# The first value groups of a decoder layer in quarters, with another order of the first loads

## The edit

The step list is reordered: each of the first tiles is normalised and evicted before the next. Value groups 0, 1 and 2 become one step (VS), in which TensorE runs them as quarters of four matmuls, one quarter per weight tile, in three banks. The six later groups' transposes of the next tile stand between the second and the third quarter. VectorE evicts the nine x tiles in two halves with a semaphore each. Dummy matmuls into an idle bank are added. SyncE no longer holds x tile 2, and the GpSimd queue holds the fourth weight tile until x tile 2 is in.

```diff
--- before.py
+++ after.py
@@ -158,17 +158,21 @@
             after(max(n + 5, u_from), "PU", h)
         put("PF", h, i)
 
-    put("NA", 0)
-    put("NA", 1)
-    put("NT", 0)
-    for j in range(9):
+    for j in range(3):
+        put("NA", j)
+        put("NT", j)
+    put("VS")
+    put("NA", 3)
+    for j in range(3):
+        put("V", 0, j)
+    put("NT", 3)
+    put("NA", 4)
+    for j in range(3, 9):
+        put("V", 0, j)
+        put("NA", j + 2)
         put("NT", j + 1)
-        put("NA", 2 if j == 0 else j + 3)
-        put("V", 0, j)
-        if j == 0:
-            put("NA", 3)
-        if j == 8:
-            put("I")
+    put("I")
+    put("NA", 11)
 
 
     nt = 10
@@ -432,8 +436,10 @@
     for i in range(len(dense)):
         if trio <= i < duo or i >= late:
             bank_of.append((i - (trio if i < duo else late)) % 3)
+        elif i == 2:
+            bank_of.append(3)
         else:
-            bank_of.append((i - (0 if i < trio else duo)) % 2)
+            bank_of.append((i - (0 if i < 2 else 1 if i < trio else duo)) % 2)
         bank_prev.append(had.get(bank_of[i]))
         had[bank_of[i]] = i
 
@@ -533,14 +539,16 @@
         pu = st.enter_context(nc.psum_tensor("pu", [P, 4, P], F32))[:]
         pos = st.enter_context(nc.psum_tensor("pos", [P, 4, P], F32))[:]
         po = st.enter_context(nc.psum_tensor("po", [P, 4, P], F32))[:]
-        for i in range(3):
+        for i in range(2):
             st.enter_context(nc.psum_tensor("over%d" % i, [P, 512], F32))
+        idle = st.enter_context(nc.psum_tensor("idle", [P, 512], F32))[:]
         pss = st.enter_context(nc.psum_tensor("pss", [P, 512], F32))[:]
     with contextlib.ExitStack() as st:
         st1 = st.enter_context(nc.psum_tensor("st1", [P, 512], F32))[:]
         st2 = st.enter_context(nc.psum_tensor("st2", [P, 512], F32))[:]
         sxp = st.enter_context(nc.psum_tensor("sxp", [P, 8, P], BF16))[:]
         dps.append(st.enter_context(nc.psum_tensor("dps2", [P, 512], F32))[:])
+        dps.append(pss)
         for i in range(2):
             st.enter_context(nc.psum_tensor("over%d" % (3 + i), [P, 512], F32))
         ssc = st.enter_context(nc.psum_tensor("ssc", [P, 512], F32))[:]
@@ -558,7 +566,7 @@
         cvb = st.enter_context(nc.psum_tensor("cvb", [P, 512], F32))[:]
 
     x_in = [S("x_in%d" % i) for i in range(3)]
-    n_act, nx_dve, ne_dve, nt_pe = S("n_act"), S("nx_dve"), S("ne_dve"), S("nt_pe")
+    nh_dve, n_act, nx_dve, ne_dve, nt_pe = S("nh_dve"), S("n_act"), S("nx_dve"), S("ne_dve"), S("nt_pe")
     d_pe, v_act, pv_act, f_act, q_dve, pf_act, g_act, g_dve, go_dve = S("d_pe"), S("v_act"), S("pv_act"), S("f_act"), S("q_dve"), S("pf_act"), S("g_act"), S("g_dve"), S("go_dve")
     c_dve, e_act, ec_act, k_dve, t_pe, t_dve = S("c_dve"), S("e_act"), S("ec_act"), S("k_dve"), S("t_pe"), S("t_dve")
     pc_dve, pw_act, pk_dve, pt_pe, pt_dve, pu_pe, pu_act = S("pc_dve"), S("pw_act"), S("pk_dve"), S("pt_pe"), S("pt_dve"), S("pu_pe"), S("pu_act")
@@ -687,21 +695,63 @@
 
         hv = lambda hh: slice(hh * P, (hh + 1) * P)
 
+        def warm(n):
+
+            for _ in range(n):
+                e.matmul(out=idle[:, 0:P], lhsT=zero_bf, rhs=ones_bf, start=True, stop=True)
+
+        def turn(i):
+            e.wait_ge(nx_dve, i + 1)
+            if i >= 2:
+                e.wait_ge(ne_dve, i - 1)
+            for k in range(KC):
+                ins = e.transpose(out=tp[i % 2][:, k, :], in_=xn[i % 3][:, k * P:(k + 1) * P], identity=ident_bf)
+                if k % 8 == 7:
+                    ins.then_inc(nt_pe, 1)
+
+        def quarter(j, q):
+            key = uses[j][q]
+            w = await_w(e, f_loads[key])
+            w_done[f_loads[key]] = (d_pe, last_use[key] + 1)
+            e.wait_ge(*((nh_dve, j + 1) if q < 2 else (ne_dve, j + 1)))
+            for k in range(4 * q, 4 * q + 4):
+                ins = e.matmul(out=dps[bank_of[j]], lhsT=hT[:, k, TAIL + j * P:TAIL + (j + 1) * P], rhs=w[:, k % 4, :], start=(k == 0), stop=(k == KC - 1))
+            if q == 3:
+                ins.then_inc(d_pe, 1)
+
         def front(s):
             kind = s[0]
-            if kind == "NT":
-                i = s[1]
-                e.wait_ge(nx_dve, i + 1)
-                if i >= 2:
-                    e.wait_ge(ne_dve, i - 1)
-                for k in range(KC):
-                    ins = e.transpose(out=tp[i % 2][:, k, :], in_=xn[i % 3][:, k * P:(k + 1) * P], identity=ident_bf)
-                ins.then_inc(nt_pe, 1)
+            if kind == "VS":
+                warm(64)
+                e.wait_ge(i_dve, 6)
+                turn(0)
+                quarter(0, 0)
+                warm(16)
+                turn(1)
+                quarter(0, 1)
+                quarter(1, 0)
+                quarter(1, 1)
+                warm(8)
+                turn(2)
+                for j, q in ((2, 0), (2, 1), (0, 2), (1, 2), (2, 2), (0, 3), (1, 3)):
+                    quarter(j, q)
+                turn(3)
+                quarter(2, 3)
+            elif kind == "NT":
+                if s[1] > 9:
+                    turn(s[1])
+            elif kind == "V" and s[1] == 0:
+                j = s[2]
+                if j > 2:
+                    bank(s)
+                    quarter(j, 0)
+                    quarter(j, 1)
+                    turn(j + 1)
+                    quarter(j, 2)
+                    quarter(j, 3)
             elif kind == "V":
                 hb, j = s[1], s[2]
                 out = bank(s)
-                if hb == 0:
-                    e.wait_ge(ne_dve, j + 1)
                 group(out, [(hT[:, k, TAIL + j * P:TAIL + (j + 1) * P], w_of(s, k // 4)[:, k % 4, :]) for k in range(KC)]).then_inc(d_pe, 1)
             elif kind == "PV":
                 hb, j = s[1], s[2]
@@ -960,7 +1010,7 @@
                 e.matmul(out=pss, lhsT=ones_bf, rhs=sq, start=True, stop=True).then_inc(R_pe, 1)
 
 
-        e.wait_ge(i_dve, 6)
+        e.wait_ge(i_dve, 5)
         for s in steps:
             front(s)
 
@@ -979,7 +1029,7 @@
                 e.wait_ge(x_in[i % 3], 16 * (i // 3 + 1))
 
                 if i >= 3:
-                    e.wait_ge(nt_pe, i - 2)
+                    e.wait_ge(nt_pe, 2 * i - 4)
                 e.activation(out=xn[i % 3], in_=xt[i % 3], func=AF.Square, accum_out=g3[:, 0:1]).then_inc(n_act, 1)
                 e.wait_ge(n_act, 3 * i + 1)
                 e.activation(out=g3[:, 1:2], in_=g3[:, 0:1], func=AF.Ln, scale=1.0 / D, bias=EPS).then_inc(n_act, 1)
@@ -1285,10 +1335,16 @@
                 i = s[1]
                 g16 = cols[:, C_GPRE:C_GPRE + KC].unsqueeze(2)
                 dst = hT[:, :, TAIL + i * P:TAIL + (i + 1) * P] if i < 9 else hTp[:, :, (i - 9) * P:(i - 8) * P]
-                e.wait_ge(nt_pe, i + 1)
                 if i == 0:
                     e.wait_ge(cols_in, 16)
-                e.tensor_tensor(out=dst, in0=tp[i % 2], in1=g16.to_broadcast([P, KC, P]), op=ALU.mult).then_inc(ne_dve, 1)
+                if i < 9:
+                    e.wait_ge(nt_pe, 2 * i + 1)
+                    e.tensor_tensor(out=dst[:, 0:8, :], in0=tp[i % 2][:, 0:8, :], in1=g16[:, 0:8, :].to_broadcast([P, 8, P]), op=ALU.mult).then_inc(nh_dve, 1)
+                    e.wait_ge(nt_pe, 2 * i + 2)
+                    e.tensor_tensor(out=dst[:, 8:KC, :], in0=tp[i % 2][:, 8:KC, :], in1=g16[:, 8:KC, :].to_broadcast([P, 8, P]), op=ALU.mult).then_inc(ne_dve, 1)
+                else:
+                    e.wait_ge(nt_pe, 2 * i + 2)
+                    e.tensor_tensor(out=dst, in0=tp[i % 2], in1=g16.to_broadcast([P, KC, P]), op=ALU.mult).then_inc(ne_dve, 1)
                 if i == 16:
                     e.tensor_tensor(out=hT[:, :, 0:TAIL], in0=tp[i % 2][:, :, P - TAIL:P], in1=g16.to_broadcast([P, KC, TAIL]), op=ALU.mult).then_inc(ne_dve, 1)
             elif kind == "C":
@@ -1627,9 +1683,9 @@
         e.memset(ap=AT[0], constant=0.0).then_inc(i_pool, 1)
         e.memset(ap=AT[1], constant=0.0).then_inc(i_pool, 1)
         for n, i in enumerate(load_behind[-1]):
-            if n == 4:
-
-                e.wait_ge(x_in[2], 32)
+            if n in (3, 4):
+
+                e.wait_ge(x_in[2], 16 * (n - 2))
             load(i)
         e.wait_ge(c_in, 16)
         for s in steps:
@@ -1678,10 +1734,6 @@
                 e.dma_start(out=cols, in_=cols_d[:, :]).then_inc(cols_in, 16)
             if i == 9:
                 e.dma_start(out=consts[:, P:NCONST], in_=consts_d[:, P:NCONST]).then_inc(c_in, 16)
-            if i == 2:
-
-                for u in range(3):
-                    e.wait_ge(w_sem[u], 16)
             if i >= 3:
                 e.wait_ge(nx_dve, i - 2)
             src = x_d[i * P:(i + 1) * P, :] if i < 9 else xp_d[(i - 9) * P:(i - 8) * P, :]
```

## The program it belongs to

```python
h = rmsnorm(x, g_pre)          # x: (L, 2048)
proj = h @ w_in                # w_in: (2048, 14336)
c_val, c_glu, c_silu, hq, hf, hi, hog, aq, a_silu, gates = split(proj)
v = hi                         # the value columns of the recurrence
```

## Baseline

| what | value |
|---|---|
| median of 3 runs | 1592.34 us (1588.79 to 1593.01) |
| profiled execution, its own time | 1593.28 us |
| its span, slowest core | 1591.7 us |
| TensorE busy over the span | 96% |
| TensorE busy from 0 to 35 us | 9.89 us |
| TensorE busy from 35 to 60 us | 25.00 us |
| TensorE busy from 60 to 100 us | 36.51 us |
| transposes of one tile | 1.87 us at first, 1.06 us later |
| VectorE's eviction of one transposed tile | 2.29 us |

### Its profile

How to read it: one execution, slowest core, us unless ns; L and a number is a source line. 1 busy time by engine, 2 the same in 40 slices (tenths; PEclk the granted TensorE clock), 3 DMA queues, 4 the chain that set the end, 5 groups by cost and what they waited for, 6 DMA issues and landing times.

```text
span 1591.7 us, 30813 instructions; the slowest of 8 cores (1580.2 to 1591.7 us)
## 1 busy us (share of the span) xinstructions
PE 1533.1 (96%) x11012; PEld 899.5 (57%) x11012; DVE 597.8 (38%) x1060; ACT 560.9 (35%) x1164; POOL 204.5 (13%) x319
## 2 busy tenths in 40 slices
PE   3999999999988999999999999999999999999997
PEld 2555555556655566655556666666666666665443
DVE  2665443665432434454244422222222222222243
ACT  3555655675554355543233311111111111111222
POOL 0001000442441011111110010010100101001000
PEclk9999999999999999999999999999999999999999
DMA  8932631567777978889797254343343433536772
GB/s 212 262 106 47 100 67 27 133 133 147 149 158 175 188 138 150 143 157 183 138 153 121 46 116 77 60 74 66 63 77 61 73 67 64 97 67 130 162 254 90
DMA packets 69250, 188.27 MB, mean 118 GB/s; under 512 B 12368, under 2 KB 22864, under 8 KB 64336
## 3 DMA queue, kind: packets, MB, share of 16 engines
q0 software_dynamic: 39824, 118.51, 45.8%
q1 hardware_dynamic: 29280, 67.79, 13.7%
HBM read 278.86 MB, written 22.54 MB: 189 GB/s over the span
## 4 chain that ended last, share of the span: by engine, by line
PE 86%; DMA 8%; DVE 2%; ACT 2%; issue 2%; SPq 1%; POOL 0%; DVEq 0%; ACTq 0%; POOLq 0%
PE dps L666 79%; DMA hgrn_s<-S0f 3%; PE dps L733 1%; DMA wu<-wt 1%; DMA S0f<-shgrn 1%; DMA xt<-xprev 1%; DMA wu<-w_outt 1%; ACT xs L983 1%; DMA xt<-x 1%; PE asc L666 0%; PE aav L666 0%; PE sav L666 0%; PE tp L698 0%; PE ssc L839 0%; SPq L1711 0%
## 5 line engine op out<-in xcount | busy, mean ns | idle before, releaser
L666 PE MATMUL dps<-hT,wu 128*128 128x384 bf16 (+2 forms) x5376 | 926.7, 328 | 3.8 <-ACT qs L1103 1.4
L666 PEld LDWEIGHTS dps<-hT,wu 128*128 128x128 bf16 x5376 | 516.6, 98 | 352.2 <-issue 13.0
L1182 ACT ACTIVATE gt<-dps,cols 128x384 f32<-128x384 f32 x144 | 83.6, 581 | 464.1 <-PE dps L666 464.0
L1623 POOL DMA_DIRECT2D wu<-wt x136 | 73.9, 545 | 924.0 <-PE dps L666 850.1
L1535 DVE SCALAR_TENSOR_TENSOR tt<-gt,dps 128x384 f32<-128x384 f32 x96 | 53.1, 553 | 262.4 <-PE dps L666 262.4
L666 PE MATMUL dps<-wu,merged 128*128 128x512 bf16 x576 | 124.8, 379 | 1.8 <-DMA wu<-w_outt 0.9
L666 PEld LDWEIGHTS dps<-wu,merged 128*128 128x128 bf16 x576 | 56.1, 98 | 70.2 <-issue 3.0
L1533 DVE SCALAR_TENSOR_TENSOR acc<-gt,dps 128x384 f32<-128x384 f32 x48 | 26.5, 553 | 145.7 <-PE dps L666 145.7
L666 PE MATMUL dps<-wu,hT 128*128 128x512 bf16 x288 | 69.3, 396 | 4.0 <-DVE hT L1291 2.5
L666 PE MATMUL dps<-ob,wu 128*128 128x384 bf16 x384 | 70.3, 326 | 0.0
L666 PE MATMUL dps<-aconv,wu 128*128 128x384 bf16 x384 | 70.3, 326 | 0.0
(11 more groups left out here) (208 smaller groups left out, 1553.4 us busy)
## 6 DMA issues: line engine op xcount, KB each, us to landing
wu<-wt POOLq DMA_DIRECT2D x136, 512.0 KB, 6.6
wu<-w_proj POOLq DMA_DIRECT2D x48, 256.0 KB, 5.5
xt<-x SPq DMA_DIRECT2D x9, 1024.0 KB, 11.3
xr<-x SPq DMA_DIRECT2D x9, 1024.0 KB, 8.7
xt<-xprev SPq DMA_DIRECT2D x8, 1024.0 KB, 8.3
S0f<-shgrn SPq DMA_DIRECT2D x32, 256.0 KB, 3.4
hgrn_s<-S0f SPq DMA_DIRECT2D x32, 256.0 KB, 3.9
wu<-w_kv POOLq DMA_DIRECT2D x16, 512.0 KB, 9.3
```

The source lines that it names most:

```text
L666: ins = e.matmul(out=out, lhsT=l, rhs=r, start=(i == 0), stop=(i == n - 1))
L1182: e.activation(out=gt[n % 2], in_=dps[bank_of[d_no[s]]][:, 0:384], func=AF.Tanh, scale=0.5, bias=cols[:, C_BGATE + i * 16 + f:C_BGATE + i ...
L1623: e.dma_start(out=view, in_=src).then_inc(sem, 16)
```

## Expected

Bound by TensorE nearly everywhere, by loads in the first 35 us. Gains of 3.3 us (third group), 1.2 us (six later groups) and half a microsecond (transfers) make about 5 us: 1587.2 us predicted, range 1583 to 1591.5.

## Timing with the edit

Run time went up by 3.0%.

The changed kernel took 1640.45 us (median; 1639.29 to 1641.59), the kernel before 1592.67 us on the same chip. The ratio is 1.0296, with a 95% interval of 1.0254 to 1.0337: it is slower, by about 48 us.

What follows compares the result with a forecast made beforehand.

Steps and rivals of the forecast that it cites:

- The third group ends near 43 us instead of 46.3.: Load-bound front: the third x tile lands near 26 us, fourth weight tile by 35 us; 3.3 us won.
- the 2 to 3 us set aside for a low clock: Last stretch of the first three value groups: extra time on about 8 us at full clock, while the clock is low.
- From there six groups with a tile's transposes each take 28.1 us.: Value groups after the third: 28.1 us instead of 29.3, 1.2 us won, by shedding waits on the eviction.
- 3.62 plus 1.06 us: Each of the six later value groups: time counted for the group plus a tile's transposes.
- Nothing later depends on absolute time, so about 5 us reach the end.: Rest of the kernel after the nine value groups: the summed gain of about 5 us is kept in full.
- The half microsecond from fuller transfers: Loads in the front: half a microsecond won from filled transfers; about 2 us were idle after 35 us.
- The strongest way to no gain: Front: fourth weight tile, sharing queues, lands near 40 us and stalls three groups; 1593 us; no chance of its own given.

## Afterwards

### Why the prediction was wrong

The main cause of the 48 us is the order of ScalarE's work in the value groups 3 to 8 (numbered from 0; the last of the nine is group 8). The changed list has ScalarE copy group j's bank before it squares tile j+2. VectorE scales tile j+2 before it evicts tile j+1, and so passes the delay on. The copy waits for group j to end, and group j+1 waits for the eviction of tile j+1. So the preparation of a tile that has nothing to do with the next group stands in its way, and group, copy, square, scale and eviction run one after another: 5.9 us of TensorE's idleness and 12.4 us for each group. With the square put ahead of the copy and nothing else altered, VectorE's order included, the ninth group ended at 74.1 us instead of 112.1, and the excess over the kernel before fell from 2.96% to 0.58%. The kernel before, with each normalisation put behind its group and one tile nearer to its use and nothing else of the change, took 1638.9 us against 1588.6. The changed kernel with its normalisations as far ahead as in the kernel before took 1.0003 of the kernel before. What VectorE's order adds by itself was not measured.

The Trainium skill (PSUM — Partial Sum Buffer, "Engine vs sequencer instructions") calls the queues of ScalarE and VectorE strictly first in, first out. The trace of the changed kernel agrees: from 46 to 112 us ScalarE stood 43.4 us in front of five copies, with the square of a tile behind each of them, and waited for no x tile in that time.

The steps of the prediction one by one:

- *The third group ends near 43 us instead of 46.3.* Right in mechanism, and too careful: it ended at 40.1 us. The third x tile landed at 23.1 us (26 was estimated), the fourth weight tile at 36.2 us (35 was estimated). Of the 2 to 3 us set aside for a low clock nothing was needed: from that tile's transposes on (1.05 us at 27.4 us) the clock was full. The dummy matmuls fell into idle time, as was said.
- *From there six groups with a tile's transposes each take 28.1 us.* This is the step that failed. They took 72 us, from 40.1 to 112.1. The sum counted matmuls and transposes and took for granted that everything they need is ready, as in the kernel before, where a tile was squared ahead of the copy and three tiles ahead of its group. What the new step list makes each engine wait for was not looked at and so stood in the sum as nothing. The runs show 5.9 us of idleness ahead of each of the groups 4 to 8 and about 2 us of low clock behind it.
- Inside that sum, a group with its transposes was counted as 3.62 plus 1.06 us. These records overlap. Where the kernel before waited for nothing, its groups began 4.35 us apart, so six take 26.1 us; of its own 29.2 us about 3 were waits, and not 1.2:

```profile
47.06 3.62 PE L666 MATMUL dps<-wu,hT 128*128 128x512 bf16 x16
...
51.41 3.62 PE L666 MATMUL dps<-wu,hT 128*128 128x512 bf16 x16
```

- The same step is too small even with the order of before. In the changed kernel with its normalisations as far ahead as in the kernel before, the six groups took 34 us: TensorE waited 1.4 and 3.3 us for evictions that stood behind the scaling of a later tile, and then ran a group at the low clock. Tiles 7 and 8 landed only at 52.3 and 57.0 us there, with the transfers busy at a share of 0.97. The prediction had said that the loads are nearly full and that a new order does not save bytes; it then drew a sum from TensorE alone.
- *Nothing later depends on absolute time, so about 5 us reach the end.* For a loss this nearly holds: 46.2 us at 199 us in the trace became 47.7 us at the end. For a gain it did not: with the normalisations as far ahead as before, 4.0 us of lead at 78 us (medians over the cores) were 2.4 us at 150 us and 0.2 us at 473 us. Why is open. The half microsecond from fuller transfers can be told apart in no run.
- *The strongest way to no gain is the held fourth weight tile.* It landed at 36.2 us and cost TensorE 2.5 us of waiting, and the third group still ended 6.3 us ahead. The rival that came about was not named.

### What to carry to other kernels

Where engines with queues of fixed order share one list of steps, walk each engine's own part of a new list for one turn of the loop: for each instruction at the head of a queue ask what it waits for, and whether something that the next group needs stands behind it. A step that drains the present group should stand behind the steps that prepare the coming ones. Some lead for the preparation helps too: with the square merely ahead of the copy 0.58% was still lost, with one tile more of lead nothing, though that run restored VectorE's order and a later tile's place as well. When the front of a kernel is bound by loads, set the landing times beside the matmuls before summing matmuls: here, even with the normalisations as far ahead as before, a third group that ended 6.7 us earlier became a ninth group 2.1 us earlier, with the transfers busy at a share of 0.97 between them.

### What the runs showed that was not expected

The clock comes on top of the wait. In the changed kernel the idle 5.9 us are followed by eight matmuls in 3.57 us instead of 1.89; with the wait filled by dummy matmuls the clock stayed full, and the time from one group to the next was 10.35 us instead of 12.4. Each wait of 5.9 us thus cost about 2 us more behind it. In the changed kernel with its normalisations as far ahead as in the kernel before, the next eight matmuls took 3.57 us behind a single wait of 3.3 us; in the one with only the square put ahead of the copy, waits of 1.5 us left them at 1.89 us.

The slow loop needs no fixed partner. In the changed kernel it closes over VectorE's eviction, in the kernel before with late normalisations over TensorE's transposes; both times the square of a tile stood behind a copy that waits for the running group.
